# Hybrid conv/S5 block on 8 cores: a new order of the weight stream, the GLU in two parts, h tiles as weight buffers, no zeroing matmuls

## The chip, the cores and the metric

One Trainium2 chip; the program runs on all 8 of its cores, each with its own copy of the instructions. Each core computes 64 of the 512 tokens. The metric is the device time of the slowest core in microseconds (us); lower is better.

## The reference

One layer of a streaming encoder block on x (1 x 512 x 2048), float32, cut to what matters:

```
h = RMSNorm_pre(x)
[b, c, v, z_conv, u, z_ssm] = h @ w_in                  # 2048 -> 6 x 1024
y_conv = silu(z_conv) * (b * causal_dwconv3(c * v))
s      = scan of  s_t = lam * s_(t-1) + Bbar u_t        # 64 groups of 16 channels, 64 complex states each
y      = gelu(Re(C s_t) + d * u_t)
y_ssm  = silu(z_ssm) * y * sigmoid(y @ w_glu + b_glu)
out    = x + RMSNorm_post(concat(y_conv, y_ssm) @ w_out)
```

## The kernel before

A core needs u for all tokens up to its own, since the state runs over the whole sequence, and the other projections for its 64 own tokens alone (c and v for two halo tokens more). Every core therefore streams all weights (w_in, w_glu, w_out) through its SBUF and does the u projection for 512 tokens.

**Units.** The weights are cut into 136 units of 512 KB (128 x 1024 float32), and TensorE works them off in one fixed order, `unit_of(i)` (lines 62 to 76). The stream is 16 units each of c, v, b, zc (the conv gate) and zs (the SSM gate), with the 16 u units put in at the positions `U_AT` (line 52); then 32 units of `out` (w_out) and 8 of `g` (w_glu). A u unit holds four k tiles of one quarter of the channels: u is computed in four quarters r of 256 columns, four units each, with three matmuls per k tile and token tile (high x high, high x low, low x high parts of float32, lines 1009 to 1011), so that it costs TensorE far more than the others. ScalarE rounds a u unit to its high part (`hi`, line 537), VectorE takes the remainder (`lo`, line 782). Ahead of the first k tile of a quarter, one matmul with a zero operand clears each of the two PSUM banks that the quarter's sums share (line 1007), and all real matmuls add to it. Below, "unit 60" and "load 60" are a position in this order.

**Buffers.** SyncE issues one load per unit, in the same order (line 369). Nine raw buffers (`RING`) take them in turn; the load into a buffer waits until TensorE has finished the unit that held it (line 368, `FREE_AT`). Eleven more (`MORE`) lie in the space of `hx`, the normalized input tiles (65,536 bytes of each partition), which u reads until its last unit. They are open from the end of the last u unit, unit 90. x_res and the post-norm gains lie in that space too and are loaded behind unit 112 (line 376).

**Jobs.** Small TensorE tasks stand at fixed ticks of the stream (`_JOBS`, line 112): transposes (`bT`, `uT`, `turn`, `lam`), the token norms (`sums`, `rows`), and for each quarter r the sums over earlier tokens (`v`), the own tokens' input (`bu`) and the output (`y`). Each has a place among four PSUM banks and waits until the job before in that bank has been taken. VectorE and ScalarE work through `DVE_ORDER` and `ACT_ORDER` (lines 131 and 146), strictly in order; both are written out in full. VectorE's part of quarter r is `piece (r, 0)` to `(r, 7)`; piece 2 folds the four token tiles' sums by a chain of complex products with `jump` (lines 828 to 835). GpSimd makes the tables of powers of lam for each quarter (lines 468 to 501), and `lam` jobs of TensorE wait for them.

**The end.** After u's last quarter (unit 90) follow zs, out units, the chain of quarter 3 (v, pieces, y), one GELU over all 8 tiles of y (line 684), the 8 g units in one block (units 110 to 117), the sigmoid, then the 16 lower out units, the row norm and the store.

Of the kernel before, what the change touches and what calls it, by code (L numbers as in the profile page):

```python
# [59 lines left out]


def unit_of(i):

# [3 lines left out]
    if i < N_TOP:
        n = i - sum(at < i for at in U_AT)
        return CHUNKS[n // KT], n % KT, 0
    if N_GLU <= i < N_GLU + JT:  # L70
        return "g", i - N_GLU, 0
    if i < N_LOW:
        n = i - N_TOP - (JT if i >= N_GLU else 0)
        return "out", n // 2, n % 2
    half, k = divmod(i - N_LOW, JT)
    return "out", JT + k, half
# [48 lines left out]
]  # L125
JOB_AT, JOBS_AFTER, JOBS_IN = {}, {}, [0] * len(JOB_BANK)
for _after, _what, _which, _slot in _JOBS:
# [4 lines left out]
    ("own", 0), ("rest", 0), ("sum", 0), ("own", 1), ("rest", 1), ("sum", 1), ("lo", 0), ("own", 2), ("rest", 2),  # L132
    ("sum", 2), ("own", 3), ("rest", 3), ("sum", 3), ("lo", 1), ("own", 4), ("rest", 4), ("sum", 4), ("rest", 5),
    ("own", 5), ("lo", 2), ("rest", 6), ("sum", 5), ("own", 6), ("rest", 7), ("sum", 6), ("own", 7), ("sum", 7),
    ("lo", 3), ("norms", 0), ("lo", 4), ("zero", 0), ("q", 0), ("rows", 0), ("q", 1), ("q", 2), ("q", 3), ("lo", 5),
# [10 lines left out]
ACT_ORDER = (
    ("round", 0), ("square", 0), ("pad", 0), ("round", 1), ("square", 1), ("hi", 0), ("round", 2), ("square", 2),
    ("round", 3), ("square", 3), ("hi", 1), ("round", 4), ("square", 4), ("round", 5), ("hi", 2), ("angles", 0),
    ("square", 5), ("round", 6), ("bT", 0), ("bT", 1), ("pad", 1), ("round", 7), ("square", 6), ("hi", 3),
    ("bT", 2), ("square", 7), ("bT", 3), ("hi", 4), ("root", 0), ("u", 0), ("decay", 0), ("uT", 0), ("hi", 5),  # L150
    ("cpad", 0), ("chunk", 0), ("halo", 0), ("turn", "c"), ("lam", (0, 0)), ("lam", (0, 1)), ("lam", (0, 2)),
    ("lam", (0, 3)), ("hi", 6), ("v", (0, 0)), ("v", (0, 1)), ("hi", 7), ("lam", (1, 0)), ("lam", (1, 1)),
    ("lam", (1, 2)), ("lam", (1, 3)), ("u", 1), ("chunk", 1), ("hi", 8), ("uT", 1), ("hi", 9), ("v", (1, 0)),
    ("v", (1, 1)), ("decay", 1), ("lam", (2, 0)), ("lam", (2, 1)), ("hi", 10), ("lam", (2, 2)), ("lam", (2, 3)),
    ("chunk", 2), ("hi", 11), ("u", 2), ("hi", 12), ("uT", 2), ("hi", 13), ("v", (2, 0)), ("v", (2, 1)),
    ("lam", (3, 0)), ("lam", (3, 1)), ("decay", 2), ("cpad", 1), ("lam", (3, 2)), ("lam", (3, 3)), ("chunk", 3),
    ("turn", "zc"), ("hi", 14), ("decay", 3), ("hi", 15), ("u", 3), ("uT", 3), ("v", (3, 0)), ("v", (3, 1)),
    ("chunk", 4), ("turn", "zs"), ("gelu", 0), ("chunk", 5), ("turn", "g"), ("half", 0),
# [28 lines left out]
def build(nc, window, own, weights, small, b_in, c_in, norm_post_g, out):  # L187
# [1038 lines left out]
```

## Time and profile before

| | us |
|---|---|
| median of 3 runs | 323.44 (321.12 to 323.93) |
| the profiled execution, its own time | 321.34 |
| its span, slowest core (2) | 319.5 |
| spans of the 8 cores | 313.9 to 319.5 |
| TensorE matmuls busy in the span | 276.1 (86%) |
| VectorE, ScalarE, GpSimd busy | 170.2, 90.6, 136.3 |
| moved by DMA | 78.64 MB, mean 246 GB/s |

The span is the time from the first to the last instruction of the slowest core; the profiled execution's own time is 1.84 us longer than it. All views below are of core 2. A timeline row gives the start, the time taken, the engine, the line, the operation and its tiles, the number of instructions merged and, in brackets, how long the engine stood idle before it and what ended that. Names of tiles leave out the buffer's number.

### The profile page before, as it was taken

The numbers are of one execution on the slowest core, as the hardware profiler recorded it, in microseconds if no ns is written. First come the engines' busy times: TensorE is split into PE (matmuls) and PEld (weight loads), VectorE is DVE, ScalarE is ACT, GpSimd is POOL, SyncE is SP. The second block draws the span as 40 slices with busy tenths as digits, with TensorE's granted clock in tenths as the row PEclk, the third lists the DMA queues.
The fourth block names the chain that finished last, engine by engine and source line by source line (L and its number), as shares of the span: only waits on it lengthen the run. The fifth ranks groups of instructions, "written<-read, shape, count | busy, mean of one in ns | idle before, by whom it ended". The sixth has DMA issues, their size and how long they took to land.

```text
span 319.5 us, 5355 instructions; the slowest of 8 cores (313.9 to 319.5 us)
## 1 busy us (share of the span) xinstructions
PE 276.1 (86%) x2080; PEld 166.1 (52%) x2080; DVE 170.2 (53%) x348; ACT 90.6 (28%) x157; POOL 136.3 (43%) x273
## 2 busy tenths in 40 slices
PE   0539999999999999999999869999999994786670
PEld 0129777647654475659847266787766521222110
DVE  1188574798002997039898078496820798001003
ACT  3276782421123111621300016532013300220002
POOL 0788877999948999925996000000000000000000
PEclk9956999999999999999999979999999996599995
DMA  7999984583848858597379997825998999999952
GB/s 197 294 334 317 327 283 138 178 246 91 267 148 232 268 198 213 154 255 246 124 182 296 329 355 232 254 70 190 282 324 273 286 330 315 338 338 332 322 219 66
DMA packets 21960, 78.64 MB, mean 246 GB/s; under 512 B 2608, under 2 KB 2736, under 8 KB 21936
## 3 DMA queue, kind: packets, MB, share of 16 engines
q1 hardware_dynamic: 21360, 77.08, 77.2%
q10 hardware_dynamic: 576, 1.23, 1.3%
q8 instruction: 16, 0.26, 0.3%
q14 instruction: 8, 0.07, 0.1%
HBM read 77.78 MB, written 0.52 MB: 245 GB/s over the span
## 4 chain that ended last, share of the span: by engine, by line
PE 70%; DMA 23%; DVE 2%; ACT 2%; SPq 1%; issue 0%; DVEq 0%; ACTq 0%
DMA w_raw<-weights 19%; PE psum L988 13%; PE psum L1009 11%; PE psum L1010 10%; PE psum L1011 10%; PE psum L1036 9%; PE psum L1040 5%; DMA xs<-window 4%; PE psum L1108 3%; PE psum L1096 2%; PE psum L1115 2%; PE psum L1007 1%; DVE w_lo L782 1%; PE psum L1079 1%; PE psum L1124 1%; PE psum L1084 1%
## 5 line engine op out<-in xcount | busy, mean ns | idle before, releaser
L1009 PE MATMUL psum<-w_hi,hx 128*128 128x256 f32 x256 | 77.7, 304 | 3.4 <-DVE w_lo L782 3.4
L1010 PE MATMUL psum<-w_lo,hx 128*128 128x256 f32 x256 | 74.4, 290 | 0.0
L1011 PE MATMUL psum<-w_hi,hx 128*128 128x256 f32 x256 | 74.1, 290 | 0.0
L1009 PEld LDWEIGHTS psum<-w_hi,hx 128*128 128x128 f32 x256 | 50.9, 199 | 15.0 <-issue 10.6
L782 DVE TENSOR_TENSOR w_lo<-w_raw,w_hi 128x1024 fp32r<-128x1024 f32 x16 | 21.7, 1355 | 56.5 <-ACT w_hi L537 56.4
L1010 PEld LDWEIGHTS psum<-w_lo,hx 128*128 128x128 f32 x256 | 51.0, 199 | 0.0
L1011 PEld LDWEIGHTS psum<-w_hi,hx 128*128 128x128 f32 x256 | 51.0, 199 | 0.0
L1036 PE MATMUL psum<-w_raw,h_own 128*32 128x512 f32 x256 | 42.2, 621 | 8.7 <-DMA par<-small 8.7
L988 PE MATMUL psum<-w_raw,h_own 128*64 128x512 f32 x192 | 44.5, 600 | 0.5 <-DMA w_raw<-weights 0.5
L1040 PE MATMUL psum<-w_raw,h_halo 128*32 128x512 f32 x128 | 32.2, 607 | 0.0
L537 ACT ACTIVATE w_hi<-w_raw 128x1024 fp32r<-128x1024 f32 x16 | 16.9, 1057 | 38.2 <-DMA w_raw<-weights 38.2
L988 PEld LDWEIGHTS psum<-w_raw,h_own 128*64 128x64 f32 x192 | 12.5, 136 | 23.6 <-issue 20.2
L988 PE MATMUL psum<-w_raw,mix_low 128*64 128x512 f32 x64 | 16.6, 612 | 7.0 <-DMA w_raw<-weights 4.8
L824 DVE TENSOR_TENSOR prod<-v_sb,b_nat 128x512 f32<-128x512 f32 x16 | 14.0, 916 | 14.7 <-ACT v_sb L611 14.6
L1036 PEld LDWEIGHTS psum<-w_raw,h_own 128*32 128x32 f32 x256 | 8.4, 111 | 19.3 <-issue 9.5
L988 PE MATMUL psum<-w_raw,mix_top 128*64 128x512 f32 x64 | 16.2, 635 | 2.5 <-DMA w_raw<-weights 2.5
L603 ACT ACTIVATE lam_t<-psum 128x512 f32<-128x512 f32 x16 | 9.4, 602 | 24.1 <-PE psum L1096 24.1
L1040 PEld LDWEIGHTS psum<-w_raw,h_halo 128*32 128x32 f32 x128 | 7.7, 113 | 13.8 <-issue 13.7
L712 DVE SCALAR_TENSOR_TENSOR hx<-xs,par,hx 128x512 fp32r<-128x512 f32 x16 | 11.4, 753 | 6.0 <-ACT hx L522 5.8
L988 PEld LDWEIGHTS psum<-w_raw,mix_low 128*64 128x64 f32 x64 | 3.6, 135 | 19.4 <-DMA w_raw<-weights 15.8
L410 POOL TENSOR_TENSOR cross<-turn 128x16 f32<-128x16 f32 (+5 forms) x24 | 13.6, 566 | 0.0
L548 ACT ACTIVATE u_prior<-psum,stats 128x256 f32<-128x256 f32 x12 | 4.8, 472 | 29.9 <-PE psum L1011 29.9
(182 smaller groups left out, 417.8 us busy)
## 6 DMA issues: line engine op xcount, KB each, us to landing
w_raw<-weights SPq DMA_DIRECT2D x136, 512.0 KB, 8.3
xs<-window SPq DMA_DIRECT2D x8, 512.0 KB, 19.6
b_nat<-b_in ACTq DMA_DIRECT2D x1, 512.0 KB, 10.7
c_nat<-c_in ACTq DMA_DIRECT2D x1, 512.0 KB, 14.5
x_res<-own SPq DMA_DIRECT2D x1, 512.0 KB, 21.5
g_post<-norm_post_g SPq DMA_DIRECT2D x2, 256.0 KB, 18.5
result<-x_res SPq DMA_DIRECT2D x4, 128.0 KB, 2.4
par<-small ACTq DMA_DIRECT2D x1, 173.0 KB, 7.5
```

Of the source, the lines that this page charges most:

```text
L410: link(tt(cross[:, :, :, 0:m], src, on_both(by[:, 1, :], m), mult))
L537: act.activation(w_hi[n % HI][:, :], w_raw[BUFFER[i]][:, :], ACT.Copy).then_inc(w_hi_ready, 1)
L712: return dve.scalar_tensor_tensor(out=out_, in0=in0, scalar=scalar, in1=in1, op0=op0, op1=op1)
L782: tt(w_lo[BUFFER[i]][:, :], w_raw[BUFFER[i]][:, :], w_hi[n % HI][:, :].bitcast(F32), sub).then_inc(w_lo_ready, 1)
L824: ins = tt(prod[:, :, :, half, :], v_sb[:, half, :, :, :], by, mult)
L988: ins = pe.matmul(psum[h * OWN:(h + 1) * OWN, bank, :], left, raw[:, h * N:(h + 1) * N], start=first, stop=last)
L1009: pe.matmul(dst, hx[:, k, 0, ts_], hi[:, cs], start=False, stop=False)
L1010: pe.matmul(dst, hx[:, k, 0, ts_], lo[:, cs], start=False, stop=False)
L1011: ins = pe.matmul(dst, hx[:, k, 1, ts_], hi[:, cs], start=False, stop=last and t % 2 == 1)
L1036: pe.matmul(psum[at:at + QTOK, bank, :], h_own[:, k, q * QTOK:(q + 1) * QTOK], raw[:, h * N:(h + 1) * N], start=k == 0, stop=k == KT - 1)
L1040: ins = pe.matmul(psum[at:at + QTOK, HALO_BANK + n, :], h_halo[:, k, :], raw[:, h * N:(h + 1) * N], start=k < 2, stop=k >= KT - 2)
L1108: ins = pe.matmul(bank[a * S:(a + 1) * S, q * S:(q + 1) * S], lam_t[:, c, q, a * S:(a + 1) * S], u_prior[:, :, at:at + H], start=True, sto ...
```

## The change

The diff changes the order and the buffers, and five pieces of the work. In the table of positions, "unit 85" and so on are new positions.

- `U_AT` is new: the first u unit is unit 1 (was 2), the quarter 3 units are 85, 86, 89, 91 (were 74, 77, 85, 90). The g units get positions of their own, `G_AT`: six behind out unit (4, 0), two behind the output of quarter 3; the other units keep their relative order.
- The eleven `MORE` buffers are laid over the first eleven k tiles of `hx`, one buffer to a tile (4,096 bytes each), and a buffer is open when the unit of quarter 3 that reads its tile is done: four from the end of unit 85, four from 86, three from 89. x_res and the gains move behind them and are loaded behind unit 110, when unit 91 is done.
- The zeroing matmuls are gone; the first matmul in each bank carries `start`.
- GELU is two instructions: tiles 0 to 5 once quarters 0 to 2 are there, tiles 6 and 7 after quarter 3. g units 0 to 5 wait for the first.
- For quarter 3, VectorE takes two of the four token tiles of u out of PSUM (`share_u`), where ScalarE took all.
- Piece 2 is one product with a table of powers and one sum; GpSimd makes the table (13 more instructions a quarter).
- `X_AT`, `_JOBS`, `DVE_ORDER` and `ACT_ORDER` are written anew to fit. In ScalarE's order `hi 0` stands before the second x slice's rounding; in VectorE's, `lo 0` stands right behind the first slice.

```diff
-U_AT = (2, 5, 8, 11, 17, 22, 33, 38, 47, 49, 57, 68, 74, 77, 85, 90)
-N_TOP = len(U_AT) + KT * len(CHUNKS)
-GLU_AFTER = 14
-N_GLU = N_TOP + GLU_AFTER
-N_LOW = N_TOP + 2 * JT + JT
-UNITS = N_LOW + 2 * JT
+U_AT = (1, 4, 8, 13, 18, 25, 34, 37, 48, 50, 59, 71, 85, 86, 89, 91)
+G_AT = (105, 106, 107, 108, 109, 110, 114, 115)
+STREAM = [(c, k, 0) for c in CHUNKS for k in range(KT)]
+N_TOP = len(U_AT) + len(STREAM)
+STREAM += [("out", k, half) for k in range(JT) for half in range(2)]
+STREAM += [("out", JT + k, half) for half in range(2) for k in range(JT)]
+UNITS = len(U_AT) + len(G_AT) + len(STREAM)
+RES_AT = N_TOP + 14
...
-_free = [0] * RING + [LAST[f"u{QUARTERS - 1}"] + 1] * MORE
+_free = [0] * RING + [U_AT[(QUARTERS - 1) * UQ + k // UQ] + 1 for k in range(MORE)]
...
-X_AT = {0: 0, 1: 2, 2: 3, 3: 5, 4: 6, 5: 8, 6: 9, 7: 11}
+X_AT = {0: 0, 1: 2, 2: 3, 3: 5, 4: 7, 5: 7, 6: 10, 7: 10}
...
-            if i == N_TOP + 16:
+            if i == RES_AT:
+                sp.wait_ge(units_done, LAST[f"u{QUARTERS - 1}"] + 1)
...
-            tt(jp[:, 1, 1, :], jp[:, 1, 1, :], jump_x[:, 0, :], add).then_inc(tables_ready, 1)
+            link(tt(jp[:, 1, 1, :], jp[:, 1, 1, :], jump_x[:, 0, :], add))
+            pw = powers[r]
+            pool.tensor_copy(pw[:, :, :, 0], lam1[:, :, qs]).then_inc(tables_ready, 1)
+            pool.wait_ge(tables_ready, r + 1)
+            for i in range(NTILE - 1):
+                known, by = pw[:, :, :, i], jp[:, 1, :, :]
+                for c in range(2):
+                    ins = tt(power_x[:, c, :, :], known, by[:, c, :].unsqueeze(1).to_broadcast([P, 2, QT]), mult)
+                link(ins)
+                tt(pw[:, 0, :, i + 1], power_x[:, 0, 0, :], power_x[:, 1, 1, :], sub)
+                ins = tt(pw[:, 1, :, i + 1], power_x[:, 0, 1, :], power_x[:, 1, 0, :], add)
+                if i < NTILE - 2:
+                    link(ins)
+            ins.then_inc(powers_ready, 1)
...
+            if r == QUARTERS - 1:
+                for t in range(2):
+                    act.activation(u_prior[:, t, :], src[:, t, :], ACT.Copy, scale=stats[:, 4, t:t + 1]).then_inc(u_taken, 1)
+                return
...
-                for r in range(QUARTERS):
+                js = slice(0, JT - JQ) if which == 0 else slice(JT - JQ, JT)
+                for r in range(QUARTERS - 1) if which == 0 else (QUARTERS - 1,):
                     await_taken(act, "y", r)
-                act.activation(y[:, :, :], y[:, :, :], ACT.Gelu_apprx_tanh).then_inc(gelu_done, 1)
+                act.activation(y[:, js, :], y[:, js, :], ACT.Gelu_apprx_tanh).then_inc(gelu_done, 1)
...
-                dve.wait_ge(tables_ready, r + 1)
-                src = sums[:, :, :, NTILE - 1]
-                for i in range(NTILE - 2, -1, -1):
-                    times_jump(prev, src, jump[r][:, 1, :, :])
-                    link(tt(prev[:, :, :], prev[:, :, :], sums[:, :, :, i], add))
-                    src = prev
-                times_jump(prev, prev, lam1[:, :, qs])
+                dve.wait_ge(powers_ready, r + 1)
+                for d in range(2):
+                    ins = tt(prev_x[:, d, :, :, :], sums[:, :, :, :],
+                             powers[r][:, d, :, :].unsqueeze(1).to_broadcast([P, 2, QT, NTILE]), mult)
+                link(ins)
+                tt(prev_i[:, 0, :, :], prev_x[:, 0, 0, :, :], prev_x[:, 1, 1, :, :], sub)
+                link(tt(prev_i[:, 1, :, :], prev_x[:, 0, 1, :, :], prev_x[:, 1, 0, :, :], add))
+                link(dve.tensor_reduce(prev[:, :, :], prev_i[:, :, :, :], AXES.X, add))
...
-                    if k == 0 and t % 2 == 0:
-
-                        pe.matmul(psum[:, U_BANK + t // 2, :], zeros[0:1, 0:1].to_broadcast([1, P]), hx[0:1, 0, 0, 0:N],
-                                  start=True, stop=False)
-                    pe.matmul(dst, hx[:, k, 0, ts_], hi[:, cs], start=False, stop=False)
+                    pe.matmul(dst, hx[:, k, 0, ts_], hi[:, cs], start=k == 0 and t % 2 == 0, stop=False)
...
-                    if k == 0:
-                        pe.wait_ge(gelu_done, 1)
+                    if k in (0, JT - JQ):
+                        pe.wait_ge(gelu_done, 1 if k == 0 else 2)
```

## Rows read from the trace of the kernel before

**Rows 1.** The page, data moved in 40 slices of 8 us, GB/s.

```profile
GB/s 197 294 334 317 327 283 138 178 246 91 267 148 232 268 198 213 154 255 246 124 182 296 329 355 232 254 70 190 282 324 273 286 330 315 338 338 332 322 219 66
```

**Rows 2.** The chain that ended last: start us, us, what.

```profile
292.80 17.12 DMA w_raw<-weights
309.97 1.10 PE psum L988 x4
```

**Rows 3.** The timeline of SyncE's issues, up to 162.95 and around 162.6.

```profile
31.85 131.05 SPq L369 DMA_DIRECT2D w_raw<-weights  x50
...
162.58 0.33 SPq L369 DMA_DIRECT2D w_raw<-weights  x1
```

**Rows 4.** Waits of SyncE's queue from 160 to 250: us in total, times, longest.

```profile
SPq L369 <- PE psum L1011: 50.0, 7, 10.5
```

**Rows 5.** Busy time by stretch: us; PE, PEld, DVE, ACT, POOL; clock, DMA share, GB/s.

```profile
64.50:132.40 67.90, 67.90 (x578) 40.38 (x578) 37.94 (x61) 15.49 (x29) 59.93 (x103) 1.00 0.68 203
132.40:162.50 30.10, 30.10 (x276) 21.94 (x276) 20.67 (x44) 9.76 (x18) 20.09 (x45) 1.00 0.65 199
...
163.00:193.00 30.00, 26.07 (x151) 16.14 (x148) 18.68 (x40) 1.74 (x2) 9.81 (x12) 0.94 0.97 307
...
245.00:310.00 65.00, 50.20 (x284) 16.07 (x280) 22.46 (x57) 8.87 (x17) 0.00 (x0) 0.90 0.96 315
sum 147.00, PE 128.27 PEld 69.14 DVE 70.89 ACT 28.06 POOL 9.81; mean PE 21.38 PEld 11.52 DVE 11.82 ACT 4.68 POOL 1.64
```

**Rows 6.** The timeline of TensorE in the first 65 us.

```profile
10.82 1.07 PE L1036 MATMUL psum<-w_raw,h_own 128*32 128x512 f32 x2
...
21.24 0.79 PE L1007 MATMUL psum<-hx,zeros 1*128 1x512 f32 x1 [7.76 <-DVE w_lo L782]
...
44.03 0.38 PE L1009 MATMUL psum<-w_hi,hx 128*128 128x256 f32 x1
...
64.40 0.33 PE L1089 MATMUL psum<-par,u_own 64*128 64x64 f32 x2
```

**Rows 7.** The timeline of ScalarE in the first 45 us.

```profile
34.94 1.06 ACT L537 ACTIVATE w_hi<-w_raw 128x1024 fp32r<-128x1024 f32 x1
...
37.57 1.14 ACT L529 ACTIVATE squares<-xs 128x512 f32<-128x512 f32 x2
...
40.79 1.33 ACT L631 ACTIVATE b_pad<-b_nat,par 128x512 f32<-128x512 f32 x2
```

**Rows 8.** The timeline of VectorE: the first remainder, then piece 2 of quarter 3.

```profile
19.96 1.22 DVE L782 TENSOR_TENSOR w_lo<-w_raw,w_hi 128x1024 fp32r<-128x1024 f32 x1
...
255.87 0.39 DVE L806 TENSOR_TENSOR prev_x<-sums,jump 128x8 f32<-128x8 f32 x4
...
259.17 0.16 DVE L809 TENSOR_TENSOR prev<-prev_x 128x8 f32<-128x8 f32 x1
```

**Rows 9.** The timeline of TensorE from 160 to 285 us.

```profile
160.60 6.23 PE L988 MATMUL psum<-w_raw,h_own 128*64 128x512 f32 x28
166.76 0.39 PE L1009 MATMUL psum<-w_hi,hx 128*128 128x256 f32 x1
...
172.70 3.65 PE L988 MATMUL psum<-w_raw,h_own 128*64 128x512 f32 x16
...
186.62 0.58 PE L1009 MATMUL psum<-w_hi,hx 128*128 128x256 f32 x1 [3.41 <-DVE w_lo L782]
...
193.99 3.65 PE L988 MATMUL psum<-w_raw,h_own 128*64 128x512 f32 x16
...
273.62 9.64 PE L988 MATMUL psum<-w_raw,y 128*64 128x512 f32 x32 [2.71 <-ACT y L684]
```

**Rows 10.** The timeline of GpSimd: two small operations.

```profile
112.10 1.32 POOL L411 TENSOR_TENSOR turn<-turn,cross 128x16 f32<-128x16 f32 x1
...
137.74 0.20 POOL L501 TENSOR_TENSOR jump<-jump,jump_x 128x8 f32<-128x8 f32 x1
```

**Rows 11.** Groups by line: the zeroing matmuls; busy us, mean ns, idle before.

```profile
L1007 PE MATMUL psum<-hx,zeros 1*128 1x512 f32 x8 | 4.5, 567 | 7.8 <-DVE w_lo L782 7.8
```

More of the change, by code:

```diff
@@ L66, in unit_of @@
         return "u", n // UQ, n % UQ
[L67 to L76, printed above, removed]
+    if i in G_AT:
+        return "g", G_AT.index(i), 0
+    return STREAM[i - sum(at < i for at in U_AT) - sum(at < i for at in G_AT)]
 LAST = {}
@@ L131 @@
 DVE_ORDER = (
[L132 to L135, printed above, removed]
+    ("own", 0), ("rest", 0), ("sum", 0), ("lo", 0), ("own", 1), ("rest", 1), ("sum", 1), ("own", 2), ("rest", 2),
@@ L136 @@
+    ("sum", 2), ("lo", 1), ("own", 3), ("rest", 3), ("sum", 3), ("own", 4), ("rest", 4), ("sum", 4), ("rest", 5),
+    ("own", 5), ("sum", 5), ("lo", 2), ("own", 6), ("rest", 6), ("rest", 7), ("sum", 6), ("own", 7), ("sum", 7),
+    ("lo", 3), ("norms", 0), ("zero", 0), ("lo", 4), ("q", 0), ("rows", 0), ("q", 1), ("q", 2), ("q", 3), ("lo", 5),
     ("lo", 6), ("piece", (0, 0)), ("piece", (0, 1)), ("lo", 7), ("piece", (0, 2)), ("piece", (0, 3)),
-    ("piece", (0, 4)), ("piece", (0, 5)), ("lo", 8), ("lo", 9), ("piece", (0, 6)), ("halo", 1), ("piece", (0, 7)),
@@ L143 @@
-    ("piece", (3, 2)), ("piece", (3, 3)), ("piece", (3, 4)), ("piece", (3, 5)), ("piece", (3, 6)),
-    ("piece", (3, 7)), ("y", 3), ("gated", 0), ("turn", "g"), ("half", 0),
+    ("piece", (0, 4)), ("piece", (0, 5)), ("piece", (0, 6)), ("piece", (0, 7)), ("piece", (1, 0)), ("lo", 8),
+    ("piece", (1, 1)), ("lo", 9), ("piece", (1, 2)), ("halo", 1), ("turn", "v"), ("piece", (1, 3)), ("lo", 10),
+    ("y", 0), ("piece", (1, 4)), ("piece", (1, 5)), ("turn", "b"), ("piece", (1, 6)), ("piece", (1, 7)), ("y", 1),
@@ L145 @@
+    ("lo", 11), ("piece", (2, 0)), ("piece", (2, 1)), ("piece", (2, 2)), ("piece", (2, 3)), ("lo", 12), ("lo", 13),
+    ("piece", (2, 4)), ("turn", "zc"), ("piece", (2, 5)), ("piece", (2, 6)), ("lo", 14), ("piece", (2, 7)),
+    ("y", 2), ("lo", 15), ("u", 3), ("piece", (3, 0)), ("piece", (3, 1)), ("piece", (3, 2)), ("turn", "zs"),
+    ("piece", (3, 3)), ("piece", (3, 4)), ("piece", (3, 5)), ("piece", (3, 6)), ("piece", (3, 7)), ("y", 3),
+    ("gated", 0), ("turn", "g"), ("half", 0),
 )
 ACT_ORDER = (
-    ("round", 0), ("square", 0), ("pad", 0), ("round", 1), ("square", 1), ("hi", 0), ("round", 2), ("square", 2),
@@ L148 @@
[L148 to L152, printed above, removed]
@@ L158 @@
-    ("chunk", 4), ("turn", "zs"), ("gelu", 0), ("chunk", 5), ("turn", "g"), ("half", 0),
+    ("round", 0), ("square", 0), ("hi", 0), ("pad", 0), ("round", 1), ("square", 1), ("round", 2), ("square", 2),
+    ("hi", 1), ("round", 3), ("square", 3), ("round", 4), ("square", 4), ("round", 5), ("bT", 0), ("bT", 1),
+    ("square", 5), ("hi", 2), ("angles", 0), ("pad", 1), ("round", 6), ("round", 7), ("square", 6), ("bT", 2),
+    ("bT", 3), ("square", 7), ("hi", 3), ("root", 0), ("hi", 4), ("decay", 0), ("u", 0), ("uT", 0), ("cpad", 0),
@@ L159 @@
+    ("uT", 2), ("lam", (3, 0)), ("lam", (3, 1)), ("lam", (3, 2)), ("lam", (3, 3)), ("turn", "zc"), ("hi", 12),
+    ("hi", 13), ("hi", 14), ("decay", 3), ("hi", 15), ("u", 3), ("v", (3, 0)), ("v", (3, 1)), ("uT", 3),
+    ("chunk", 4), ("turn", "zs"), ("gelu", 0), ("gelu", 1), ("chunk", 5), ("turn", "g"), ("half", 0),
 )
@@ L217, in build @@
     hx, _ = place("hx", [P, KT, 2, SEQ], F32R, r_h)
-    x_res, n = place("x_res", [P, 2, N], F32, r_h)
+    for s in range(MORE):
+        w_raw.append(place(f"w_raw{RING + s}", [P, UW], F32, r_h + s * UW * 4)[0])
+        w_lo.append(place(f"w_lo{RING + s}", [P, UW], F32R, r_h + s * UW * 4)[0])
+    x_res, n = place("x_res", [P, 2, N], F32, r_h + MORE * UW * 4)
     g_post, n = place("g_post", [P, 2, N], F32, n)
@@ L247, in build @@
     turn[2] = buf("turn2", [P, 2, QT, OWN + 1])
-    jump = [buf(f"jump{s}", [P, 2, 2, QT]) for s in range(QUARTERS)]
+    jump = buf("jump", [P, 2, 2, QT])
     zeros = buf("zeros", [P, 8], F32R)
     jump_x = buf("jump_x", [P, 2, QT])
+    powers = [buf(f"powers{s}", [P, 2, QT, NTILE]) for s in range(QUARTERS)]
+    power_x = buf("power_x", [P, 2, 2, QT])
     r_u = region(NTILE * UN * 4)
@@ L800, in row_norms @@
             tt(inv, inv, x_, mult).then_inc(norms_ready, 1)
-        def times_jump(dst, src, by):
-            for c in range(2):
-                for d in range(2):
-                    ins = tt(prev_x[:, d, c, :], src[:, c, :], by[:, d, :], mult)
-            link(ins)
-            tt(dst[:, 0, :], prev_x[:, 0, 0, :], prev_x[:, 1, 1, :], sub)
-            link(tt(dst[:, 1, :], prev_x[:, 0, 1, :], prev_x[:, 1, 0, :], add))
         def quarter(r, piece):
@@ L944, in _ @@
                 input_matrix(which)
+            elif what == "u":
+                share_u()
             elif what == "piece":
@@ L975, in _, with await_u @@
     def _(pe):
+        def await_u(r):
+            if r < QUARTERS - 1:
+                pe.wait_ge(u_taken, (r + 1) * (NTILE + 1))
+            else:
+                pe.wait_ge(u_taken, r * (NTILE + 1) + 2)
+                pe.wait_ge(u_shared, 3)
         def unit(i, step):
@@ L1014, in unit @@
             elif name == "out":
-                if i == N_TOP:
-                    pe.wait_ge(u_taken, QUARTERS * (NTILE + 1))
+                if k == 0 and part == 0:
+                    await_u(QUARTERS - 1)
                 if part == 0 and k % JT == 0:
@@ L1086, in job @@
             elif what == "uT":
-                pe.wait_ge(u_taken, (which + 1) * (NTILE + 1))
+                await_u(which)
                 for j in range(JQ):
```

52 lines of the change are left out of this document (29 added, 23 removed), and 14 rows, old and new, of the table _JOBS.

## The prediction

> **What bounds the kernel now.** I read the chain of waits first. Its last link but the tail is a weight load that lands at 309.92 (292.80 + 17.12), and one unit's matmuls follow it [rows 2]; the span ends at 319.5, so 9.6 us of norm and store stand behind the last weight. Next the busy time by stretch: from 64.5 to 162.5 TensorE is never idle (67.90 of 67.90, 30.10 of 30.10) while DMA moves only 203 and 199 GB/s; from 245 to 310 it is the other way round, TensorE busy 50.20 of 65.00 and DMA at a 0.96 share with 315 GB/s [rows 5]. So TensorE sets the pace first and the weights set the end. The question is what the transfers do in between, and the page's slices show it: 296, 329, 355 GB/s in slices 22 to 24 (168 to 192 us), then 232, 254, 70, 190 (192 to 224), then 282 and more [rows 1]. In 160 to 250 the issuing queue stood 50.0 us behind u matmuls, the longest time 10.5 [rows 4]: nine buffers were full and a long unit held the next one. What is not moved there has to be moved at the end.
>
> That gives the form of the sum. The first load of the late stretch that I can place is load 60: SyncE's rows up to 162.95 end with the fiftieth load since number 11, and it is issued at 162.58 [rows 3], when unit 51 is done. From there 76 loads of 512 KB and 1 MB of x_res and gains, 78 units of 0.524 MB, 40.9 MB, took until 309.92: 147.3 us, 278 GB/s. I predict when unit 51 is done, and at what rate those 40.9 MB then flow.
>
> **The change part by part.**
>
> *Start.* Now the first u unit waits for its remainder, which starts at 19.96, and its matmuls start at 21.24 after 7.76 us of idle time [rows 6, 8]. With the new orders `hi 0` and `lo 0` need only the first x slice and weight unit 1, which is there at 10.82, when its matmuls begin [rows 6]: 10.82 + 1.06 (a rounding, [rows 7]) + 1.22 (a remainder, [rows 8]) = 13.1, 8.1 us earlier. Most of that is lost again. The second pair of `bT` transposes now stands ahead of the third u unit and needs b padded a second time, which ScalarE does behind `hi 2` and the sines. `hi 2` starts when its weights land, 34.94, as the fifteenth transfer in both orders; what lay behind it before ended at 37.57, and the padding takes 1.33 [rows 7]: 38.9. From there stands the list of work that took 44.03 to 64.40 before, 20.4 us [rows 6], and a wait ahead of it costs clock: behind the 3.41 us wait a u unit took 186.62 to 193.99, 7.37 us, against 166.76 to 172.70, 5.94 [rows 9], so 1.4 more. 38.9 + 20.4 + 1.4 = 60.7, a gain of 3.7. Bounds: nothing, if the norms' `rows` job, which now comes earlier, waits as well; 8.1, if `bT` doesn't wait.
>
> *To unit 51.* The same units come until then. Gone are four zeroing matmuls of quarters 1 and 2: the eight took 4.5 together [rows 11], the two of the start at the lower clock, so some 0.45 each, 1.8. Three `lam` jobs move behind unit 51, and others are bunched in one PSUM bank, where each waits for ScalarE's copy; I set these against each other and keep 0.3 us of loss. Gain 1.5, bounds 0 and 3. Unit 51 is done and load 60 issued at 162.58 - 3.7 - 1.5 = 157.4.
>
> *The stream from there.* Before, u units 68, 74, 77, 85, 90 came too close for nine buffers and then closed them. Now units 60 to 84 hold one u unit, so that short units free buffers at about the rate at which loads land, and the h tiles give four buffers at the end of unit 85 and four at that of 86. Is it without a gap? A load of 0.524 MB at 318 GB/s takes 1.65 us. TensorE after unit 51: 128.27 us of work in the stretches together [rows 5]; six u units of 5.94 and 78 short ones of 0.89 (28 instructions, seven units, in 6.23, [rows 9]) make 35.6 + 69.4, so 23 are left for jobs, about half before unit 85. Up to the end of 85: three u units, 31 short ones and 11 of jobs, 17.8 + 27.6 + 11 = 56.4, so 213.8. That frees load 94, the thirty-fourth after load 60, due in an unbroken stream at about 157.4 + 35 x 1.65 = 215.2 or a little later. It fits with no slack; I add 1 us.
>
> *Rate.* 315 GB/s held over 65 us [rows 5], 327 in the mean of slices 22 to 24, 329 in slices 33 to 38, 307 from 163 to 193 with TensorE busy [rows 1, 5]. I take 318, near the longest stretch: 40.9 MB take 128.6 us. 157.4 + 128.6 + 1 = 287.0. Ends: 124.3 us and 133.2 us.
>
> The Trainium skill, DMA: Bandwidth & Descriptors, section Specifications, gives about 358 GB/s of HBM for one core of a pair; no stretch of rows 1 holds that, and by it the sum would be 114 us for the same bytes, so that TensorE would set the end instead.
>
> *TensorE's own end.* 157.4 + 128.3 = 285.7, with starved and slow units in it [rows 5, 9], so it is no later than the weights.
>
> *The last chain, which the change is named for.* Piece 2 goes from 255.87 to 259.33, 3.5 us [rows 8], to five small operations, 1.2 by the 0.16 to 0.39 of these rows; GELU's second part lets six g units run before quarter 3, where all eight began at 273.62 after a wait [rows 9]. I cost all of it, and `share_u`, at nothing: the weights of the end run on through that wait, and TensorE, once it went on, met them again. Without that cover (weights early) it is worth up to the 2.71 us of that wait and 2.3 of piece 2.
>
> *GpSimd.* 13 operations a quarter at 0.20 each when free, 2.6 us, up to 1.32 when not [rows 10], 17 us. Queued behind them are the next quarter's tables, for which TensorE's `lam` jobs wait. Quarter 2's were done at 137.94 [rows 10], and are needed inside unit 50, which I place near 155: 17 us of cover, of which the tables of quarters 0 and 1 take 5 when free. Hidden.
>
> Sum: 287.0 + 9.6 = 296.6 of span, + 1.84 (the execution's own 321.34 less 319.5) = **298** us, against 321.34 of the profiled execution and 323.44 in the median, 7% less.
>
> **The rivals.**
>
> - *The stream breaks where it fits without slack* (TensorE late at units 85 to 91, by late weights or a wait of VectorE's `lo`). For it: the remainder before unit 68 came 3.41 late [rows 9]. One such gap costs the 10.5 us of the longest wait [rows 4], less what overlaps; the time is 303 to 309. If each of five late u units waited 3.41 and then ran 7.37, 24 us of TensorE: 285.7 + 24 + 1.1 + 8.5 + 1.84, 321, no change; against it, the clock was 1.00 wherever TensorE didn't wait [rows 5].
> - *The change doesn't do what it says*: the h tiles are opened, but the stream is cut to nine buffers' reach as before, and only the start and the zeroing pay: 321.3 - 5.2 = 316. Against it: short units from 60 to 84.
> - *GpSimd late.* At 17 us a quarter, two quarters less the 17 of cover: TensorE waits 17 before unit 51, and 298 + 17 = 315. Against it: 1.32 is one row among many near 0.2. The Trainium skill, SBUF — State Buffer, section Who interferes with whom, says that a VectorE instruction with two SBUF inputs and a GpSimd one that reads SBUF block each other for a whole instruction; the 1.32 agrees with it, and it speaks against this part of the change.
> - *Slower*: all eight cores stream without pause for 130 us beside busy TensorE, and the rate doesn't hold. From 192 to 200 it was 232 GB/s [rows 1]: 176 us, 157.4 + 176 + 11.4 = 345. It decides below 40.9 MB / 156 us = 262 GB/s (beyond 325, over 1% slower). Against it: 307 at a 0.97 share from 163 to 193 with TensorE busy 26.07 of 30 [rows 5].
>
> **How the numbers follow.** Unbroken stream 0.68 (290 to 303 by the bounds of start and rate); one break 0.13 (303 to 309); late u units, late GpSimd or little done, 309 to 318, 0.10; no change 0.05; slower 0.04. The range of 290 to 311 leaves out some 2 in 10. A measurement of this kernel tells about 1% from no change: faster 0.91, same 0.05, slower 0.04.
>
> **What would show it.** Right: the first u matmul near 13 and a TensorE wait that ends near 39; no slice below 290 GB/s from 168 us on; load 94 issued near 214; the last weight landing near 287; 9.6 us behind it; g units 0 to 5 without a wait. Wrong: a slice like the 70 in the middle, `lam` waiting for GpSimd, u matmuls waiting for `lo` by 3 us, or TensorE busy to the end.

## The result and the profile after

The changed kernel takes 300.25 us in the median (299.19 to 301.8), the kernel before 322.48 on the same chip; the ratio is 0.932, 95% interval 0.925 to 0.940. The forecast was 298 in a range of 290 to 311. Ratios below are against the kernel before on the chip of the same runs, and they leave out runs in which one die ran slower; a few medians of the later kernels still contain such runs, so kernels are compared by ratios.

The page of the profile after, its first part, the clock and the GB/s of the forty slices (7.4 us each):

```profile
span 297.4 us, 5306 instructions; the slowest of 8 cores (291.7 to 297.4 us)
PE 263.5 (89%) x2072; PEld 162.4 (55%) x2072; DVE 163.9 (55%) x263; ACT 90.0 (30%) x155; POOL 153.5 (52%) x325
PEclk9979979999999999999999999999999999999997
GB/s 154 305 345 291 337 340 231 273 103 264 131 293 102 199 290 210 136 211 286 307 162 304 285 270 325 332 344 247 326 333 323 343 303 333 317 339 345 334 133 72
```

The slices of [rows 1] had 70 and 190 in the middle of the late stretch; from the 22nd slice to the 38th, the last full one before the final weight, the lowest here is 247. By stretch (us, TensorE busy, clock, DMA share, GB/s):

```profile
62.48:154.56 92.08, 92.08 (x835) 1.00 0.70 212
154.56:193.00 38.44, 35.69 (x276) 1.00 0.97 300
193.00:215.00 22.00, 22.00 (x164) 1.00 0.97 307
215.00:245.00 30.00, 30.00 (x278) 1.00 0.99 325
245.00:290.00 45.00, 36.59 (x188) 1.00 0.90 301
```

The kernel before, in the stretch that holds its gap:

```profile
193.00:245.00 52.00, 52.00 (x443) 1.00 0.73 229
```

So in 193 to 245 the transfers rose from 229 GB/s to 307 and 325. The last window of the changed kernel runs 2.2 us past its last weight; up to that weight, from 245 to 287.83, it moves 316 GB/s. The chain of waits after still ends with weights (start, us, what; rows in between left out):

```profile
171.91 8.02 DMA w_raw<-weights
...
250.48 19.03 DMA w_raw<-weights
...
270.37 17.46 DMA w_raw<-weights
```

The last weight lands at 287.83 (270.37 + 17.46) and the span ends at 297.4: a tail of 9.57, as before [rows 2]. The 22.15 us between the two profiled executions (321.34 and 299.19) split at load 60: it is issued at 154.60 instead of 162.58, 7.98 us earlier, and from there to the last weight it takes 133.2 us instead of 147.3, 14.1 less.

```profile
154.60 0.33 SPq L369 DMA_DIRECT2D w_raw<-weights  x1
```

TensorE's waits on the slowest core (us in total, times, longest):

```profile
PE psum L1064 <- DMA par<-small: 10.3, 1, 10.3
PE psum L1020 <- DMA w_raw<-weights: 6.2, 14, 0.9
PE psum L1037 <- DVE w_lo L801: 4.6, 2, 2.3
PE psum L1101 <- ACT b_pad L649: 2.7, 1, 2.7
PE psum L1020 <- ACT y L703: 1.0, 1, 1.0
```

The early wait for the second padding of b (L649) is there, as is a short one for GELU's second part (L703). The two for a remainder (L801) stand ahead of the first u unit and of u unit 71; the long list at the end is for weights.

### The profile page after: what moved, and what is told of

Read it like the earlier page. It is cut to its first block, busy times and chain, and to the rows that moved or that the text cites. A ratio compares the mean times of both kernels' runs of the same rounds, so it can differ in the third digit from the quotient of the medians.

```text
span 297.4 us, 5306 instructions; the slowest of 8 cores (291.7 to 297.4 us)
## 1 busy us (share of the span) xinstructions
PE 263.5 (89%) x2072; PEld 162.4 (55%) x2072; DVE 163.9 (55%) x263; ACT 90.0 (30%) x155; POOL 153.5 (52%) x325
## 4 chain that ended last, share of the span: by engine, by line
PE 68%; DMA 22%; ACT 4%; SPq 3%; DVE 1%; issue 0%; DVEq 0%; ACTq 0%
PE psum L1020 16%; DMA w_raw<-weights 15%; PE psum L1037 10%; PE psum L1038 9%; PE psum L1039 9%; PE psum L1064 8%; DMA xs<-window 7%; PE psum L1068 5%; PE psum L1124 3%; PE psum L1136 3%; PE psum L1143 3%; SPq L369 1%; SPq L374 1%; ACT hx L536 1%; PE psum L1107 1%; ACT squares L543 1%
## 5 line engine op out<-in xcount | busy, mean ns | idle before, releaser
L1037 PE MATMUL psum<-w_hi,hx 128*128 128x256 f32 x256 | 76.1, 297 | 4.6 <-DVE w_lo L801 4.6
L1039 PE MATMUL psum<-w_hi,hx 128*128 128x256 f32 x256 | 73.8, 288 | 0.0
L1037 PEld LDWEIGHTS psum<-w_hi,hx 128*128 128x128 f32 x256 | 50.5, 197 | 14.7 <-DVE w_lo L801 9.7
L1039 PEld LDWEIGHTS psum<-w_hi,hx 128*128 128x128 f32 x256 | 50.3, 197 | 0.0
L801 DVE TENSOR_TENSOR w_lo<-w_raw,w_hi 128x1024 fp32r<-128x1024 f32 x16 | 22.1, 1385 | 36.3 <-ACT w_hi L551 36.0
L845 DVE TENSOR_TENSOR prod<-v_sb,b_nat 128x512 f32<-128x512 f32 x16 | 16.5, 1069 | 23.4 <-ACT v_sb L629 23.3
L417 POOL TENSOR_SCALAR prep<-prep 128x32 f32<-128x32 f32 x27 | 14.1, 524 | 2.3
L1020 PE MATMUL psum<-w_raw,mix_top 128*64 128x512 f32 x64 | 14.7, 595 | 0.0
L947 DVE TENSOR_TENSOR z_gained<-psum,g_post 128x512 f32<-128x512 f32 x2 | 1.4, 692 | 23.5 <-ACT z_scratch L674 23.5
## 6 DMA issues: line engine op xcount, KB each, us to landing
x_res<-own SPq DMA_DIRECT2D x1, 512.0 KB, 13.7
g_post<-norm_post_g SPq DMA_DIRECT2D x2, 256.0 KB, 13.8
```

The source lines that it names most:

```text
L417: return pool.tensor_scalar(out_, in_, s1, None, op0)
L801: tt(w_lo[BUFFER[i]][:, :], w_raw[BUFFER[i]][:, :], w_hi[n % HI][:, :].bitcast(F32), sub).then_inc(w_lo_ready, 1)
L845: ins = tt(prod[:, :, :, half, :], v_sb[:, half, :, :, :], by, mult)
L1020: ins = pe.matmul(psum[h * OWN:(h + 1) * OWN, bank, :], left, raw[:, h * N:(h + 1) * N], start=first, stop=last)
L1037: pe.matmul(dst, hx[:, k, 0, ts_], hi[:, cs], start=k == 0 and t % 2 == 0, stop=False)
L1039: ins = pe.matmul(dst, hx[:, k, 1, ts_], hi[:, cs], start=False, stop=last and t % 2 == 1)
```

## The experiments

The edits are cut to the entries that change, and long lines are shortened.

**The h tiles as buffers, taken away.** All eleven further buffers open at the end of unit 91:

```diff
-_free = [0]*RING + [U_AT[(QUARTERS-1)*UQ + k//UQ] + 1 for k in range(MORE)]
+_free = [0]*RING + [LAST[f"u{QUARTERS-1}"] + 1]*MORE
```

> The changed kernel, but its eleven further buffers all open only when the last u unit (91) is done, as in the kernel before; everything else stays. Theory (the h tiles as buffers carry the stream through the late u units): from the end of unit 85 (near 213 us) to that of unit 91 (near 234) only some six loads can be issued instead of the twelve or so that the transfers could take; six loads of 1.65 us are missing, less what is still under way: a slice near 100 GB/s or lower around 220 to 235, the last weight 6 to 10 us later, 306 to 310 us in all. Rival (the new places of the u units are enough, the h tiles add nothing): no more than 1 us, 300 to 301.

Ratio 0.969 (0.963 to 0.976), 312.1 us: 12 us above the changed kernel. The windows of this run:

```profile
193.00:215.00 22.00, 22.00 (x182) 1.00 0.88 283
215.00:245.00 30.00, 30.00 (x289) 1.00 0.60 199
245.00:290.00 45.00, 33.75 (x164) 0.92 0.99 325
```

In 215 to 245 it moves 199 GB/s where the changed kernel moves 325, and TensorE is busy in all of it: 30 us x 126 GB/s are 3.8 MB, 12 us at 318. The rival falls, and the loss is a little above the range expected. What is left, 3% below the kernel before, belongs to the other parts.

**The h tiles as buffers, alone, in the kernel before** (order, zeroing, GELU and start as they were):

```diff
-_free = [0]*RING + [LAST[f"u{QUARTERS-1}"] + 1]*MORE
+_free = [0]*RING + [U_AT[(QUARTERS-1)*UQ + k//UQ] + 1 for k in range(MORE)]
...
-    x_res, n = place("x_res", [P, 2, N], F32, r_h)
+    w_raw.append(place(f"w_raw{RING+s}", [P, UW], F32, r_h + s*UW*4)[0])
+    x_res, n = place("x_res", [P, 2, N], F32, r_h + MORE*UW*4)
```

> The kernel before with one thing of the change: the eleven further buffers lie over the h tiles and open with the u units of the last quarter (74, 77, 85), x_res and the gains behind them; order, zeroing, GELU and the start stay as before. Theory (the closed buffers made the gap at 192 to 224 us): most of the gap is filled, the last weight 8 to 11 us earlier, 311 to 314 us. Rival (without the u units moved apart the nine buffers run dry before unit 74, so tiles alone give little): -1 to -4, 318 to 321.

Ratio 0.981 (0.977 to 0.985), 316.6 us: 6 us gained, between what theory and rival gave.

```profile
193.00:245.00 52.00, 52.00 (x440) 1.00 0.85 264
203.00:213.00 10.00, 10.00 (x96) 1.00 0.29 94
```

264 GB/s against 229 before and 307 to 325 after. A gap of 94 GB/s stays from 203 to 213: in the old order the nine buffers stand full behind u unit 74, and the first tile opens only when that unit ends, at 210.93 on this core. Tiles alone give 6 us, the other parts without them 10 (0.969), both together 21 to 22: the tiles are worth more with the other parts than alone. That the new order is the part that does it fits the gap; no run has the tiles and the order by themselves.

**The zeroing matmuls put back:**

```diff
+if k == 0 and t % 2 == 0:
+    pe.matmul(psum[:, U_BANK + t//2, :], zeros[0:1, 0:1].to_broadcast([1, P]),
+              hx[0:1, 0, 0, 0:N], start=True, stop=False)
-pe.matmul(dst, hx[:, k, 0, ts_], hi[:, cs], start=k == 0 and t % 2 == 0, stop=False)
+pe.matmul(dst, hx[:, k, 0, ts_], hi[:, cs], start=False, stop=False)
```

> The changed kernel with the eight zeroing matmuls put back, two ahead of each quarter's first u matmuls; nothing else. Theory (TensorE sets the pace up to unit 51, the weights behind it): the four of quarters 1 and 2 move load 60 back by 4 x 0.45, and with it the end: +1.8, about 302. The two of quarter 0 add up to 0.9 if no wait swallows them; those of quarter 3 cost nothing, since TensorE waits for weights behind them. Rival A: they are swallowed by gaps at the head of the u units, 0 us. Rival B: every instruction of TensorE counts, +4.5, 304 to 305.

Ratio 0.945 (0.940 to 0.949), 1.1 to 1.2% above the changed kernel (0.932, and 0.934 below), some 4 us with intervals that reach from 1 to 6. The time alone doesn't separate +1.8 from +4.5; the trace does better:

```profile
L1039 PE MATMUL psum<-hx,zeros 1*128 1x512 f32 x8 | 3.9, 493 | 1.5 <-DVE w_lo L801 1.5
PE psum L1105 <- ACT b_pad L649: 1.6, 1, 1.6
```

Those of quarter 0 are swallowed: TensorE waits 1.6 us for `b_pad` instead of 2.7, and unit 13 ends at 60.7 in the mean of the cores, 61.2 in the changed kernel. From there to the end of unit 51 every core takes 94.35 us instead of 92.08: four matmuls cost 2.27, 0.57 each, more than their 0.49 busy time. Those of quarter 3 are not free as I had said: with them unit 85, on whose end load 94 waits, takes 6.6 instead of 6.0. That this is the rest of the loss is argued, not shown: the last weight lands at 288.9 in the mean of the cores, and at 285.1 and 286.9 in the two profiles of the changed kernel, so one profile can't show 2 us.

**The last chain as before:**

```diff
-G_AT = (105, 106, 107, 108, 109, 110, 114, 115)
+G_AT = (110, 111, 112, 113, 114, 115, 116, 117)
-(161, "y", 3, 1), (165, "turn", "g", 3)
+(157, "y", 3, 1), (167, "turn", "g", 3)
-("gelu", 0), ("gelu", 1)
+("gelu", 0)
...
```

> The changed kernel with the last chain as before: one GELU over all eight tiles, the eight g units together as units 110 to 117, the last y and turn jobs where they were; the new piece 2 and the shared copy of u stay. Theory (the weights cover the last chain): TensorE waits 1 to 4 us at unit 110, but the buffers behind it hold the stream for some of that, 0 to +1.5 us, 300 to 302. Rival (the part that names the change carries the gain): TensorE waits at unit 110 longer than it has slack there (8 us at unit 110 now, 0.3 at unit 121), and what it loses moves the end: +3 to +6, 303 to 306.

Ratio 0.938 (0.932 to 0.943), 302.3 us, 0.5% above the changed kernel and within its interval.

```profile
PE psum L1019 <- ACT y L702: 2.7, 1, 2.7
PE psum L1019 <- DVE mix_low L942: 2.3, 1, 2.3
```

TensorE ends unit 110 at 263.5 in the mean of the cores instead of 253 to 254, 9 to 10 us later, and the end moves by 1 to 2: the weights cover it. The two-part GELU and the moved g units carry little of the gain; the new piece 2 and `share_u`, which stay here, were not put back.

**The second pair of bT transposes later:**

```diff
-(13, "bT", 2, 0), (13, "bT", 3, 1)
+(18, "bT", 2, 0), (18, "bT", 3, 1)
-("square", 6), ("bT", 2), ("bT", 3), ("square", 7), ("hi", 3), ("root", 0)
+("square", 6), ("square", 7), ("hi", 3), ("bT", 2), ("bT", 3), ("root", 0)
```

> The changed kernel with the second pair of bT transposes moved from ahead of the third u unit (8) to behind unit 9, and ScalarE's copies of them behind the fourth rounding. Theory (the wait of 2.7 us for the second padding of b is on the path through load 60 to the end): unit 8 starts when its remainder is there, near 39.1 instead of 41.2, and, with a shorter wait in front of it, runs in 6.0 instead of 7.5 on the cores where it ran slowly: unit 51, load 60 and the end all 2 to 3.5 us earlier, 297 to 298. Rival (unit 13, which needs the last h tiles and its own remainder, takes up the gain): within 0.7 us of the changed kernel.

Ratio 0.933 (0.927 to 0.938): no gain that the times show. The third u unit does start earlier (38.9 instead of 41.2 on core 5). Of 2.5 us won at its end (45.0 instead of 47.5, mean of the cores), 1.3 are left at the end of unit 13 and of unit 51 (152.0 instead of 153.3), less than the 2 to 3.5 expected. A gain of 1.3 us, 0.4%, would lie within the interval: the result fits the rival, but doesn't rule out so small a gain.

**The changed kernel again, beside three others on one chip.**

> The changed kernel itself, unchanged, once more, so that the three kernels beside it stand against it on one chip: 298 to 302 us.

Ratio 0.934 (0.930 to 0.938), 301.9 us.

**x_res behind the last weight:**

```diff
             sp.wait_ge(units_done, LAST[f"u{QUARTERS - 1}"] + 1)
-            sp.dma_start(x_res[:, :, :], own).then_inc(res_in, 16)
...
+    sp.dma_start(x_res[:, :, :], own).then_inc(res_in, 16)
     for half in range(2):
         sp.wait_ge(result_ready, half + 1)
```

> The changed kernel with the load of x_res (0.5 MB, needed only by the last addition) moved from the middle of the stream to behind the last weight. Theory (from load 60 on the transfers set the end, byte by byte): the last weight lands 1.65 us earlier (0.524 MB at 318 GB/s), x_res lands under 3 us behind it, under the norm that follows: -1.5 to -2, about 298.5. If x_res and the gains are slower than their bytes (unit 111 landed 5.5 us behind 110), up to -2.5. Rival (buffers, not bytes, set the rate at the end): 0.

Ratio 0.928 (0.924 to 0.932), by the ratios 1.7 us less than the kernel beside it, as the bytes say, though the intervals overlap a little. In the mean of the cores unit 110 lands at 245.0 and 111 at 248.5; with x_res between, at 244.3 and 250.4. Both fit an end that follows the bytes in this part of the stream; the time alone doesn't show it.

**Earlier start and x_res last together**, the edits of the runs with the later bT transposes and with x_res last, and

```diff
-("square", 5), ("hi", 2), ("angles", 0)
+("hi", 2), ("square", 5), ("angles", 0)
-("own", 5), ("sum", 5), ("lo", 2)
+("own", 5), ("lo", 2), ("sum", 5)
```

> The changed kernel with x_res last and, besides, the second pair of bT transposes behind unit 9 and the third rounding ahead of one square on ScalarE, its remainder ahead of one sum on VectorE. Theory (load 60 moves with TensorE's start and the end moves with load 60): the third u unit starts near 37.8 instead of 41, unit 51 ends 2 to 3.5 us earlier, and with x_res last the end comes 3.5 to 5.5 us earlier than the changed kernel's: 295 to 297. Rival (the transfers of all cores are bound together from the start, so that an earlier load 60 only finds a lower rate): only what x_res gives, 298 to 299.

> The kernel with the earlier start and x_res last once more, unchanged, beside the next one: ratio to the kernel before 0.918 to 0.925, 296 to 298 us.

Ratios 0.921 (0.916 to 0.925) and 0.925 (0.920 to 0.929), that is 296.8 and 298.2 us, 3 to 4 below the changed kernel. Against x_res alone, 1 to 2.5 us are the start's, and the intervals don't separate them. Of core 2, first run:

```profile
155.00:165.00 10.00, 10.00 (x72) 1.00 0.93 314
165.00:170.00 5.00, 5.00 (x26) 1.00 0.67 197
165.00:175.00 10.00, 6.96 (x62) 0.99 0.83 298
```

Unit 51 ends at 151.1 in the mean of the cores, 2.4 earlier than in the changed kernel beside it, but unit 70 ends at 179.3, as it did there. Load 68 waits for u unit 59 behind nine full buffers, and the transfers fall to 197 GB/s. Yet TensorE's idle time isn't a wait for weights: on this core those of unit 67 land at 166.47 and those of unit 68 at 169.32, and unit 67 starts at 174.54. Ahead of it stands quarter 1's `y` job, which needs the last piece of that quarter from VectorE (`state_ready`; the profile gives this wait no releaser and writes "issue"):

```profile
173.14 0.68 DVE L731 SCALAR_TENSOR_TENSOR state<-state,by_sin 128x512 f32<-128x512 f32 x1
173.92 0.69 PE L1152 MATMUL psum<-state,c_all 128*32 128x64 f32 x32 [3.04 <-issue]
```

On all eight cores the job starts 0.10 us behind that piece. Behind unit 71, whose weights now land earlier, 1.7 of the 2.4 us are there again (its end comes at 186.0 instead of 187.7, mean of the cores). What the early start is worth at the end stays open.

**Unit 59 moved to place 64** in that kernel:

```diff
-U_AT = (1, 4, 8, 13, 18, 25, 34, 37, 48, 50, 59, 71, 85, 86, 89, 91)
+U_AT = (1, 4, 8, 13, 18, 25, 34, 37, 48, 50, 64, 71, 85, 86, 89, 91)
-("lam", (2, 1)), ("hi", 10), ("lam", (2, 2)), ("lam", (2, 3)), ("chunk", 2)
+("lam", (2, 1)), ("lam", (2, 2)), ("lam", (2, 3)), ("chunk", 2), ("hi", 10)
-("lo", 10), ("y", 0), ("piece", (1, 4)), ("piece", (1, 5))
+("y", 0), ("piece", (1, 4)), ("piece", (1, 5)), ("lo", 10)
```

> The same kernel with the u unit 59 moved to place 64, its rounding and its remainder behind the jobs they now come after. In the run with the earlier start the nine buffers stood full behind unit 59, load 68 waited for it, a stretch of 165 to 170 moved 197 GB/s, and TensorE reached unit 70 no earlier than without the early start. Theory (what the early start wins is lost at the buffers behind unit 59): with five short units ahead of it the loads flow on, no stretch below 280 GB/s between 155 and 180, the end 1.5 to 2.5 us earlier: 294 to 296. Rival (TensorE then waits for the remainder of unit 64 behind VectorE's scan, and the chain of the second quarter comes later): -0.5 to +2.

Ratio 0.926 (0.922 to 0.930), beside 0.925 for the kernel it was made from: the rival.

```profile
PE psum L1036 <- DVE w_lo L800: 3.2, 1, 3.2
```

Unit 70's weights land 1.3 us earlier (172.9 instead of 174.2, mean of the cores), but TensorE waits 3.2 us on this core for the remainder, which VectorE makes behind the scan of quarter 1; unit 70 ends 1.2 later than without the move (179.7 and 178.5, mean), and unit 80's weights land 0.7 later. So what the early start wins is not lost at the buffers behind unit 59; both runs wait for VectorE's quarter 1.

**The lam jobs of quarters 1 and 2 put back:**

```diff
-(57, "lam", (1, 0), 2), (57, "lam", (1, 1), 1), (57, "lam", (1, 2), 0), (58, "lam", (1, 3), 2)
+(54, "lam", (1, 0), 2), (55, "lam", (1, 1), 2), (56, "lam", (1, 2), 2), (57, "lam", (1, 3), 2)
-(80, "lam", (2, 0), 2), (82, "lam", (2, 1), 2), (84, "lam", (2, 2), 2), (86, "lam", (2, 3), 3)
+(75, "lam", (2, 0), 2), (77, "lam", (2, 1), 2), (78, "lam", (2, 2), 2), (80, "lam", (2, 3), 3)
```

> The changed kernel with the lam jobs of quarters 1 and 2 as in the kernel before: those of quarter 1 each behind another step (ticks 54 to 57) in one bank, those of quarter 2 all four ahead of unit 51. Theory (together with the zeroing they make the 6.0 us that the stretch to unit 51 is shorter): a lam job between two b units takes 0.74 us (1.60 against 0.86), three of them come ahead of unit 51 again, 2.2, and the bunching of quarter 1 saved 1.3: unit 51 ends 3 to 3.7 us later, load 60 with it, the end 2 to 3.7 us later, 302.5 to 304. Rival (weights and buffers between units 60 and 71 hold the stream anyway): unit 51 later, but the end by less than 1.

Ratio 0.941 (0.938 to 0.945): 0.7 to 0.9% above the changed kernel, 2 to 3 us. From unit 13 to the end of unit 51 seven cores take 94.5 to 94.8 us instead of 92.08, one 95.7. The end moves as the theory has it, unit 51 by less: 2.4 us, not 3 to 3.7. The changed kernel's rows show what a lam job costs between two b units:

```profile
153.48 1.94 PE L1020 MATMUL psum<-w_raw,h_own 128*64 128x512 f32 x8
155.35 0.66 PE L1124 MATMUL psum<-par,lam 128*128 128x128 f32 x4
155.93 1.94 PE L1020 MATMUL psum<-w_raw,h_own 128*64 128x512 f32 x8
```

Two units and a job take 2.45 us (153.48 to 155.93); two units alone take 1.72 (0.86 each, where no job stands between), so a job is 0.73.

**Two of three u matmuls left out**, to see what stands behind TensorE:

```diff
-pe.matmul(dst, hx[:, k, 0, ts_], lo[:, cs], start=False, stop=False)
-ins = pe.matmul(dst, hx[:, k, 1, ts_], hi[:, cs], start=False, stop=last and t % 2 == 1)
```

> The changed kernel with only the first of the three u matmuls of each step and tile: the two with the rounding remainders of h and of the weights are left out, so some 4 us of each of the sixteen u units is gone, 63 us of TensorE. Measures the floor that transfers and the recurrence's chain set. Theory (the transfers hold 315 to 320 GB/s on all eight cores when nobody holds them up): 78.65 MB in 246 to 250 us from near 8 us on, and 9.6 behind them, 265 to 270. Rival (the quarters' chain through GpSimd's tables, done at 176 for the last quarter, or VectorE, sets the end): 275 to 285, with gaps in the transfers.

288.8 us, ratio 0.896 (0.893 to 0.900). Neither number was right; the rival's mechanism was.

```profile
8.00:50.00 42.00, 31.58 (x184) 0.92 0.99 326
100.00:155.00 55.00, 41.87 (x317) 0.91 0.72 226
193.00:245.00 52.00, 41.89 (x318) 0.90 1.00 327
PE psum L1122 <- POOL powers L504: 11.2, 2, 6.7
POOL 43%; PE 27%; DMA 19%; issue 6%; ACT 1%; DVE 1%; SPq 1%; DVEq 0%; ACTq 0%; POOLq 0%
```

Of TensorE's busy time 43 us are gone (220.2 instead of 263.5, not the 63 of the estimate: what is left runs at a lower clock, 0.92 in the mean of this core against 0.98), and the kernel is 12 us shorter. From 100 to 155 TensorE is no longer full, yet the transfers stay at 226 GB/s, because units wait behind lam jobs and these wait 11.2 us for GpSimd's tables (the `powers` copy, L504, releases them). In the chain of this run GpSimd has the largest share, 43%: it is what stands next.

## Why the prediction came out as it did

**What bounds the kernel** was read rightly: TensorE up to load 60, the weights as what ends it, 9.6 of tail (9.57). The other signs are mixed: load 94 and the last weight came near their times and g units 0 to 5 ran without a wait, but the first u matmul came late, and "no slice below 290 GB/s from 168 us on" failed (270 in 171.0 to 178.4, 247 in 200.7 to 208.2).

**The start was mis-sized: 3.7 us of gain predicted at unit 13, 2.0 measured** (the work behind it starts at 62.41 after, at 64.40 before [rows 6]). TensorE's rows after (start, us):

```profile
10.34 1.94 PE L1064 MATMUL psum<-w_raw,h_own 128*32 128x512 f32 x8 [10.34 <-DMA par<-small]
16.27 0.39 PE L1037 MATMUL psum<-w_hi,hx 128*128 128x256 f32 x1 [2.31 <-DVE w_lo L801]
40.39 1.13 PE L1101 MATMUL psum<-par,b_pad 128*128 128x128 f32 x8 [2.67 <-ACT b_pad L649]
41.21 0.53 PE L1037 MATMUL psum<-w_hi,hx 128*128 128x256 f32 x1
```

The first u matmul came at 16.27, not 13.1: the sum took its weights as there at 10.82, and on this core they landed at 13.81 (10.6 to 13.8 over the eight, the first u matmul at 13.0 to 16.3). The bT wait was foreseen, but at 38.9, not 40.39. The failed step is "`hi 2` starts when its weights land, 34.94": they landed at 34.48, but ScalarE first copied the first bT pair and squared twice, and rounded at 36.32. Behind it stand 1.28 us of table load before the sines:

```profile
36.32 1.04 ACT L551 ACTIVATE w_hi<-w_raw 128x1024 fp32r<-128x1024 f32 x1
37.38 1.28 ACT L528 ACT_TABLE_LOAD   x1
38.93 1.32 ACT L649 ACTIVATE b_pad<-b_nat,par 128x512 f32<-128x512 f32 x2
```

**The stretch to unit 51 was mis-sized: 1.5 us predicted, 6.0 measured** (98.1 to 92.08). The gain lies outside the bounds of 0 to 3. The zeroing was sized nearly right (1.8, against 2.27 shown). The failed term is "I set these against each other and keep 0.3 us of loss" for the moved `lam` jobs: putting them back costs 2.4. Some 1.3 of the 6.0 remain unexplained; the stretch holds the same matmuls but for four zeroing ones and the twelve of three `lam` jobs, so they lie in the order, but of the other moved jobs none was put back by itself.

**The stream had no break**, as the likeliest case said, though it was thinner in places: load 94 was issued at 212.62 (213.8 predicted) and landed at 218.42, 1.56 us behind load 93. It came in time because unit 51 was done 2.8 us early: from there to the end of unit 85 TensorE took 58.0 us, not the 56.4 of the sum. The first experiment shows that the tiles carry this place.

**The stream from load 60 was mis-sized: 128.6 us and 1 us of slack predicted, 133.2 measured** (40.9 MB, 307 GB/s). More than half of the 4.6 us isn't rate. Load 60 lands at 158.93, 4.33 us behind its issue, while load 59, issued at 153.14, is under way until 157.25; the sum counts it like every other, with 1.65. From that landing on, the other 40.4 MB take 128.9 us, 313 GB/s, where 318 would take 127.0. The rate held 325 where the tiles were open (215 to 245), 316 from there to the last weight, where x_res and gains pass (unit 111 lands 5.5 us behind 110, 3.9 more than one unit's 1.65 for 1.05 MB), but 300 and 307 ahead of 215, where the nine buffers still stand behind u units (load 68 is issued at 169.18, when unit 59 is done). The Trainium skill, DMA: Bandwidth & Descriptors, section Specifications, has about 358 GB/s for one core of a pair; the fullest long stretches here, with all eight cores at work, hold 325 to 330 (327 over 52 us in the last run, 330 over the 55 us from 245 in the kernel before with the tiles), and the measurement decides.

**The last chain at nothing** fits: putting GELU and the g units back costs 1 to 2 us with the weights as cover, within the intervals.

**GpSimd as "hidden" holds for what the sum looked at, and missed another way.** It does 17 us more (153.5 us busy), and no `lam` job waits for its tables; the last run shows that this rests on a full TensorE. But the new order puts VectorE's scan of quarter 1 beside those tables. The same pair of instructions in quarter 1 and in quarter 3, when GpSimd is through (at 178.9 on this core):

```profile
161.90 6.13 DVE L874 TENSOR_TENSOR_SCAN state<-decay,state 128x512 f32<-128x512 f32 x2
250.43 2.34 DVE L874 TENSOR_TENSOR_SCAN state<-decay,state 128x512 f32<-128x512 f32 x2
```

From the start of the scan to VectorE's last piece, quarter 1 takes 13.7 to 14.3 us over the eight cores (one other step of 0.7 stands in it) and quarter 3 6.2 on each. In the kernel before, GpSimd is through at 170 to 174, quarter 1's scan starts at 188 to 191, and it takes 7.3 to 8.6. The blocking that the prediction's GpSimd rival names fits this, but no run moves GpSimd's work, so the cause is argued. TensorE's `y` job of quarter 1 waits up to 2.3 us for that piece here, up to 3.2 with the earlier start; what that costs at the end no run shows.

Two terms were too favourable (start by 1.7, stream by 3.6 with the slack used up) and one too cautious (the stretch, by 4.5); the span came out at 297.4 instead of 296.6. That they cancel to 0.8 us is luck. The range holds the result too, but not because every term kept its bounds: the stretch left them, and the stream's 133.2 us lie at its slow end, 133.2.

## What to carry to other kernels

Where two resources take turns as the bound, price a change by the transfer that marks the turn: when is it issued, and at what rate do the remaining bytes flow behind it. Buffers must be priced together with the order they serve: buffers alone gave 6 us, the rest alone 10, both 21 to 22. And before crediting an earlier start, look for the next place where it meets another engine: here, of 2.4 us won at unit 51, none was left at unit 70, where TensorE stood behind VectorE with its weights already there.

## What was not expected of the hardware

The same wait left TensorE at different clocks. Behind the bT wait core 0 (2.8 us of wait) and core 5 (2.7) run the same third u unit like this:

```profile
39.50:45.49 5.99, 5.99 (x55) 1.00 0.98 334
41.21:48.71 7.50, 7.50 (x55) 0.77 0.89 310
```

At a granted clock of 1.00 (2.4 GHz) it takes 5.99 us; on core 5 part of it ran at 1.2 GHz, 0.77 in the mean, and it took 7.50. Across the eight cores it takes 5.99 to 7.95. The length of the wait alone doesn't order them: over the eight it is 2.1 to 3.3 us. With the zeroing back, where the wait is 1.3 to 1.6 us on every core, all eight take 5.98 to 6.00. So with a little more work ahead of it, and a shorter wait, the clock held behind it. Of the 3.9 us between the first and the last core of the changed kernel at the end of unit 13 (59.25 and 63.18), 2 come from the slower third u unit.
